# Two score maps of a differential head: issue order of the score matmuls and of their maxima

## The chip, the cores and the metric

One core of a Trainium2 chip runs the whole program in one launch. The metric is the device time of one execution in microseconds. The engines that matter here are TensorE (PE for matmuls, PEld for its weight loads), VectorE (DVE) and ScalarE (ACT).

## The reference, cut to what matters

One step of an encoder layer: a projection, two groups of attention heads that read the same stream (8 latent heads, 4 differential heads), an output projection, and a mixture of experts. The change is in the differential heads. Each has two score maps with 64 channels each; both go through a softmax, and the second is subtracted from the first with a weight lambda:

```python
def diff_core(q, k, v, lam, mask):
    s = jnp.einsum('bqhcd,bkhcd->bchqk', q, k).astype(jnp.float32) * DIFF_SCALE
    if mask is not None:
        s = jnp.where(mask, s, -jnp.inf)
    p = jax.nn.softmax(s, axis=-1)
    a = (p[:, 0] - lam * p[:, 1]).astype(v.dtype)
    return jnp.einsum('bhqk,bkhe->bqhe', a, v)
```

The mask is causal in chunks of 64 positions: block i of 128 queries sees (i + 1) * 128 keys. There are 8 such blocks of 1024 prompt positions, and one block of 64 sample positions with 320 keys.

## The kernel before, in words

The program runs in stages: projections, attention, output projection with layer norm and routing, experts, final norm. Within attention all 8 latent heads come first and then the 4 differential heads. Each head has 9 tiles (blocks of queries), taken in the order `ORDER = [7, 6, 4, 8, 0, 2, 1, 3, 5]` (line 97). Tile i has (i + 1) * 128 keys, tile 8 is the sample block with 320 keys. Tiles 4 to 7 are called big. Text below writes "tile 7" for the tile with i = 7.

A tile goes through these operations, each a small function that waits on semaphores, works, and increments one:

- `scores` (PE, line 730): q times k into PSUM. A differential tile has two maps. Map m reads partitions 64 m to 64 m + 63 of `hq` and `hk`, so its contraction lies in one half of the array's rows, and writes two PSUM banks of its own, 2 m and 2 m + 1. Up to 512 columns go into one matmul; one f32 matmul shows as two passes (two MATMUL and two LDWEIGHTS records) in the trace. After the last matmul of a map `s_made` is incremented.
- `maxima` (DVE, line 1352): a memset of the masked corner (not for tile 8), then a reduce over the keys that writes the negated maximum `nmax`; it increments `max_done`.
- `exps` (ACT, line 1072): for each map an exponential from PSUM into `pr` and a read of the accumulated row sum; it increments `exp_done`.
- `mix` (DVE, line 1368): waits for both exponentials of a tile and adds the second map, times its weight, to the first.
- `turn_p` (PE, line 749): transposes of the mixed map, 128 keys each, into banks 4 and 5.
- `pT_copy` (ACT line 1086 for the first four blocks, DVE line 1362 for the others of a big tile): PSUM to SBUF.
- `values` (PE, line 767): the transposed map times v, 128 keys a matmul.
- `o_copy` (DVE, line 1378): a reciprocal of the first map's row sum and a scaled copy into `merged`.

The order is written out by hand: each engine has a function `step2` (PE line 780, ACT line 1098, DVE line 1388) that is run once for each tile index k, and each engine does in it its part for several tiles of the sequence. For the differential heads:

- PE: map 0 of the scores of tile k + 3, transposes of k + 1, values of k, map 1 of the scores of k + 3.
- DVE: maximum of map 0 of k + 3, pT copy of k + 1, mix of k + 2, output copy of k, maximum of map 1 of k + 3.
- ACT: pT copy of k + 1, both exponentials of k + 3.

An engine's queue is served in order, so a wait holds up all that stands behind it. In `scores` the wait that frees the PSUM banks is

```python
need(pe, S["exp_done"], a.s + m - 1)
```

where `a.s` is the number of maps ahead of tile a. For a differential tile this means that the exponential of map m of the tile before is done. SP loads the next heads' q, k and v (`load_diff`, line 485) when the values of an earlier head are done.

Of the kernel before, what the change touches and what calls it, by code (L numbers as in the profile page):

```python
# [33 lines left out]
NT = SEQ // P  # L34
# [6 lines left out]
HM, QD, VM = 8, NOPE + ROPE, 64  # L41
# [55 lines left out]
ORDER = [7, 6, 4, 8, 0, 2, 1, 3, 5]  # L97
# [36 lines left out]
def need(eng, sem, value):  # L134

    if not isinstance(value, int) or value > 0:
        eng.wait_ge(sem, value)


def build(nc, a, out):  # L140
    with ExitStack() as ctx:  # L141
# [3 lines left out]
        def sem(name):  # L145
            return ctx.enter_context(nc.semaphore(name))
# [170 lines left out]
        S = {n: sem(n) for n in names}  # L317
# [4 lines left out]
        head_s = [sem(f"head_s{p}") for p in range(2)]  # L322
        samp_s = [sem(f"samp_s{p}") for p in range(2)]
# [17 lines left out]
        def settle(eng):  # L341


            eng.sem_inc(S["settled"], 1)  # L344
# [251 lines left out]
        def _(pe):  # L596
# [130 lines left out]

            def scores(a, maps):  # L730

                R, n0 = a.rows, (SEQ if a.i == NT else 0)
                width = DD if a.diff else QD
                for m in maps:
                    pair = m if a.diff else a.p
                    if m == 0 and a.i == ORDER[0]:
                        pe.wait_ge(head_s[a.hp], 48 * (HM // 2) + 64 * (a.j + 1) if a.diff else 48 * (a.j + 1))
                    if m == 0 and a.i == NT:
                        pe.wait_ge(samp_s[a.hp], 48 * (HM // 2 + a.j + 1) if a.diff else 48 * (a.j + 1))
                    need(pe, S["exp_done"], a.s + m - 1)  # L740
                    if a.i == NT:
                        settle(pe)
                    for c0 in range(0, a.keys, 512):
                        c1 = min(a.keys, c0 + 512)
                        mm = pe.matmul(ps[0:R, 2 * pair + c0 // 512, 0:c1 - c0], hq[a.hp][m * DD:m * DD + width, a.i * P:a.i * P + R],  # L745
                                       hk[a.hp][m * DD:m * DD + width, n0 + c0:n0 + c1], start=True, stop=True)
                    mm.then_inc(S["s_made"], 1)

            def turn_p(a):

                if a.diff:
                    pe.wait_ge(S["mix_done"], a.u - MLA_TILES + 1)
                else:
                    pe.wait_ge(S["exp_done"], a.s + 1)
                for half in range(2 if a.big else 1):
                    if half == 0:
                        need(pe, S["pT_lo"], a.u)
                    else:
                        need(pe, S["pT_hi"], a.bigs)
                    if a.i == NT:  # L760
                        settle(pe)
                    for b in range(4 * half, min(a.blocks, 4 * half + 4)):
                        w = min(P, a.keys - b * P)
                        mm = turn(4 + half, (b % 4) * P, pr[a.p][0][0:a.rows, b * P:b * P + w], a.rows, w)
                    mm.then_inc(S["t_hi" if half else "t_lo"], 1)

            def values(a):
                V = VD if a.diff else VM
                pe.wait_ge(S["o_done"], a.u + 1)
                pe.wait_ge(S["pT_lo"], a.u + 1)  # L770
                if a.big:
                    pe.wait_ge(S["pT_hi"], a.bigs + 1)
                for b in range(a.blocks):
                    w = min(P, a.keys - b * P)
                    vb = NT + b if a.i == NT else b
                    mm = pe.matmul(ps[0:a.rows, 6 + a.p, 0:V], pT[a.p][0:w, b, 0:a.rows], hv[a.hp][0:w, vb, 0:V],  # L776
                                   start=b == 0, stop=b == a.blocks - 1)
                mm.then_inc(S["o_made"], 1)

            def step2(diff, j, k):  # L780


                a, near, b, two, one = (Tile(diff, j, k + n) for n in range(5))
                if one.exists and not one.diff:
                    scores(one, (0,))
                if two.exists and two.diff:
                    scores(two, (0,))
                if near.exists and near.diff:
                    turn_p(near)
                if a.exists:  # L790
                    values(a)
                if two.exists and two.diff:
                    scores(two, (1,))
                if b.exists and not b.diff:
                    turn_p(b)

# [5 lines left out]
            for k in range(-4, 0):  # L802
                step2(False, 0, k)
            with pe.Fori(0, HM // 2 - 1) as j:
                for k in range(PAIR):
                    step2(False, j, k)
            for k in range(PAIR):
                step2(False, HM // 2 - 1, k)
# [135 lines left out]
            for t in range(NT + 1):  # L944
# [3 lines left out]
                for half in range(2):  # L948
                    for k in range(2):
                        mm = pe.matmul(ps[0:R, b + half, :], const[0:R, C_ID:C_ID + R], yy[t][0:R, k, 512 * half:512 * (half + 1)],  # L950
                                       start=k == 0, stop=k == 1)
# [264 lines left out]
        def _(ve_):  # L1216
# [135 lines left out]
            def maxima(a, maps):  # L1352

                for m in maps:
                    pair = m if a.diff else a.p
                    ve_.wait_ge(S["s_made"], a.s + m + 1)
                    sc = ps[0:a.rows, 2 * pair:2 * pair + 2, :].rearrange("p b c -> p (b c)")
                    if a.i < NT:
                        ch(v.memset(sc[0:64, a.keys - 64:a.keys], NEG))
                    v.tensor_reduce(nmax[pair][0:a.rows, :], sc[:, 0:a.keys], AX.X, ALU.max, negate=True).then_inc(S["max_done"], 1)  # L1360

            def pT_copy(a):
                w = a.blocks - 4
                ve_.wait_ge(S["t_hi"], a.bigs + 1)
                ve_.wait_ge(S["o_made"], a.u + 1)
                v.tensor_copy(pT[a.p][:, 4:4 + w, :], ps[:, 5, 0:w * P].rearrange("p (k r) -> p k r", r=P)).then_inc(S["pT_hi"], 1)

            def mix(a):

                R, n = a.rows, a.keys  # L1370
                ve_.wait_ge(S["exp_done"], a.s + 2)
                ch(v.reciprocal(rsum[a.p][0:R, 1:2], psums[a.p6][1][0:R, :]))
                ch(v.scalar_tensor_tensor(out=mixc[a.p][0:R, :], in0=psums[a.p6][0][0:R, :], scalar=rsum[a.p][0:R, 1:2],
                                          in1=neglam[0:R, :], op0=ALU.mult, op1=ALU.mult))
                v.scalar_tensor_tensor(out=pr[a.p][0][0:R, 0:n], in0=pr[a.p][1][0:R, 0:n], scalar=mixc[a.p][0:R, :],  # L1375
                                       in1=pr[a.p][0][0:R, 0:n], op0=ALU.mult, op1=ALU.add).then_inc(S["mix_done"], 1)

            def o_copy(a):

                V = VD if a.diff else VM  # L1380
                col = HM * VM + (2 * a.j + a.hp) * VD if a.diff else (2 * a.j + a.hp) * VM
                ve_.wait_ge(S["exp_done"], a.s + a.maps)
                ch(v.reciprocal(rsum[a.p][0:a.rows, 0:1], psums[a.p6][0][0:a.rows, :]))
                ve_.wait_ge(S["o_made"], 2 + a.u + 1)
                v.tensor_scalar(merged[0:a.rows, a.i, bass.ds(col, V)], ps[0:a.rows, 6 + a.p, 0:V],
                                rsum[a.p][0:a.rows, 0:1], None, ALU.mult).then_inc(S["o_done"], 1)

            def step2(diff, j, k):

                a, b, c, two, one = (Tile(diff, j, k + n) for n in range(5))  # L1390
                if b.exists and b.big and not b.diff:
                    pT_copy(b)
                if one.exists and not one.diff:
                    maxima(one, (0,))
                if two.exists and two.diff:
                    maxima(two, (0,))
                if b.exists and b.big and b.diff:
                    pT_copy(b)
                if c.exists and c.diff:
                    mix(c)  # L1400
                if a.exists:
                    o_copy(a)
                if two.exists and two.diff:
                    maxima(two, (1,))

            ve_.sem_inc(S["o_done"], 2)
            for k in range(-4, 0):
                step2(False, 0, k)
# [6 lines left out]
            with ve_.Fori(0, HM // 2 - 1) as j:  # L1415
                ch.enter(j, PAIR - 2 + PAIR)
                for k in range(PAIR):
                    step2(False, j, k)
            ch.leave(HM // 2 - 1)
            for k in range(PAIR):  # L1420
                step2(False, HM // 2 - 1, k)
# [394 lines left out]
```

## Time and profile before

| | |
|---|---|
| median of 3 runs | 1299.16 us (1298.9 to 1299.76) |
| span of the profiled execution | 1295.3 us |
| PE busy | 1170.6 us (90%) |
| DVE busy | 549.1 us (42%) |
| ACT busy | 346.3 us (27%) |
| mean granted clock of PE | 0.947 |
| score matmuls (line 745), busy | 156.1 us, 416 passes |
| differential heads, from about 524 to 657 us | 133 us |

The span is the time from the first to the last instruction of one execution that was taken with the profiler on; the runs' times are those of whole executions. Busy shares are over the whole span. Matmuls are pipelined and their ends are modelled, so a record of PE is longer than the time until the next can start. The granted clock is the share of 2.4 GHz at which PE ran.

### The profile page before, as it was taken

To read this page: it belongs to the slowest core of one execution; us is meant where nothing else is said; L and a number is where in the kernel's file an instruction comes from. 1 tells how busy PE (TensorE), PEld (TensorE's weight loads), DVE (VectorE), ACT (ScalarE), POOL (GpSimd) and SP (SyncE) were. 2 spreads that over 40 slices of the span, in tenths; PEclk is the share of its full clock that TensorE was granted. 3 is DMA by queue.
4 is the path that set the end of the run, shared out by engine and by line. 5 is a ranking of instruction groups with operands and counts; after the bars stand their busy time and mean duration, and the time that the engine had idled before them with its cause. 6 is when DMAs were issued, how large, how long until landed. Compare 5 with 4: busy or idle time off the path is not lost. (4 is left out here: it accounts for less than half of the span.)

```text
span 1295.3 us, 16601 instructions
## 1 busy us (share of the span) xinstructions
PE 1170.6 (90%) x5385; PEld 793.8 (61%) x5385; DVE 549.1 (42%) x1494; ACT 346.3 (27%) x787; POOL 199.5 (15%) x210
## 2 busy tenths in 40 slices
PE   5799999999599999999969999459999999999881
PEld 4588888888287878666648887334444444444330
DVE  2422222222256565788856787712211112221166
ACT  2312222222145454555542221101111111111111
POOL 0100000000061000000012432211111111111147
PEclk9799999999899999999979988679999999999986
DMA  8612222222791313111021111357999998889082
GB/s 274 204 39 87 87 87 86 86 79 70 183 339 41 79 39 100 61 60 61 1 71 50 66 65 52 111 181 272 340 353 339 322 331 304 307 312 320 25 316 98
DMA packets 174089, 204.02 MB, mean 158 GB/s; under 512 B 46032, under 2 KB 143760, under 8 KB 174032
## 3 DMA queue, kind: packets, MB, share of 16 engines
q1 hardware_dynamic: 164240, 185.42, 44.5%
q0 software_dynamic: 9792, 17.88, 3.7%
q8 instruction: 31, 0.51, 0.2%
q14 instruction: 26, 0.21, 0.1%
HBM read 171.75 MB, written 47.23 MB: 169 GB/s over the span
## 5 line engine op out<-in xcount | busy, mean ns | idle before, releaser
L902 PE MATMUL ps<-wgu,hgT 128*128 128x512 f32 x512 | 226.9, 596 | 1.5 <-DVE hgT L1561 1.5
L745 PE MATMUL ps<-hk,hq 64*128 64x512 f32 (+9 forms) x416 | 156.1, 502 | 8.5 <-DMA hv<-v_d 4.0
L902 PEld LDWEIGHTS ps<-wgu,hgT 128*128 128x128 f32 x512 | 95.4, 191 | 110.3 <-issue 110.3
L629 PE MATMUL ps<-w_in_sb,xT 128*128 128x512 f32 (+2 forms) x360 | 134.2, 373 | 9.5 <-DVE w_in_rest L1290 9.5
L629 PE MATMUL ps<-w_in_sb,xTl 128*128 128x512 f32 (+2 forms) x360 | 128.8, 358 | 0.0
L776 PEld LDWEIGHTS ps<-hv,pT 128*128 128x128 f32 (+2 forms) x936 | 115.3, 190 | 21.1 <-issue 8.8
L629 PE MATMUL ps<-w_in_rest,xT 128*128 128x512 f32 (+2 forms) x360 | 127.8, 355 | 0.0
L1083 ACT ACTIVATE pr<-ps,nmax 128x1024 f32<-128x1024 f32 (+5 forms) x144 | 102.7, 713 | 84.1 <-DVE nmax L1360 69.2
L776 PE MATMUL ps<-hv,pT 128*128 128x64 f32 (+5 forms) x936 | 121.3, 274 | 0.0
L920 PE MATMUL ps<-wdn,hidT 128*128 128x512 f32 x256 | 115.3, 593 | 1.1 <-DVE hidT L1573 1.1
L1360 DVE TENSOR_REDUCE nmax<-ps 128x1 f32<-128x1024 f32 (+5 forms) x144 | 104.3, 726 | 8.6 <-PE ps L745 4.2
L1567 DVE TENSOR_TENSOR hid<-sil,ps 128x256 f32<-128x256 f32 x32 | 13.5, 421 | 206.0 <-ACT sil L1184 206.0
L745 PEld LDWEIGHTS ps<-hk,hq 96*128 96x128 f32 (+3 forms) x416 | 63.8, 184 | 58.0 <-issue 38.6
L629 PEld LDWEIGHTS ps<-w_in_sb,xT 128*128 128x128 f32 x360 | 69.0, 192 | 20.9 <-DVE w_in_rest L1290 10.1
L629 PEld LDWEIGHTS ps<-w_in_rest,xT 128*128 128x128 f32 x360 | 69.2, 192 | 11.7 <-issue 2.2
L920 PEld LDWEIGHTS ps<-wdn,hidT 128*128 128x128 f32 x256 | 46.2, 190 | 47.7 <-issue 46.4
L629 PEld LDWEIGHTS ps<-w_in_sb,xTl 128*128 128x128 f32 x360 | 68.9, 191 | 9.5
L599 PE MATMUL ps<-const,pr 128*128 128x128 f32 (+2 forms) x468 | 71.0, 278 | 2.9 <-DVE pr L1375 2.9
L958 ACT ACTIVATE pT<-ps 128x512 f32<-128x512 f32 (+2 forms) x120 | 53.8, 459 | 72.0 <-PE ps L599 71.9
L1724 POOL DMA_INDIRECT pair_d<-y,tab x32 | 32.3, 1009 | 252.8 <-DVE y L1579 244.2
L1184 ACT ACTIVATE sil<-ps 128x256 f32<-128x256 f32 x32 | 12.3, 384 | 205.9 <-PE ps L902 205.9
L599 PEld LDWEIGHTS ps<-const,pr 128*128 128x128 f32 (+2 forms) x468 | 52.9, 147 | 20.1 <-issue 9.1
(178 smaller groups left out, 1534.1 us busy)
## 6 DMA issues: line engine op xcount, KB each, us to landing
wgu<-in_w_exp_gate SPq DMA_DIRECT2D x32, 1024.0 KB, 7.3
wgu<-in_w_exp_up SPq DMA_DIRECT2D x32, 1024.0 KB, 10.6
wdn<-in_w_exp_down SPq DMA_DIRECT2D x32, 1024.0 KB, 13.6
yy<-pair_d SPq DMA_DIRECT2D x8, 1024.0 KB, 12.5
w_in_raw<-in_w_in SPq DMA_DIRECT2D x3, 2048.0 KB, 10.2
x_in<-in_x_prompt SPq DMA_DIRECT2D x8, 512.0 KB, 3.2
w_raw<-in_w_out SPq DMA_DIRECT2D x1, 4096.0 KB, 14.9
xr<-in_x_prompt SPq DMA_DIRECT2D x8, 512.0 KB, 3.3
```

Of the source, the lines that this page charges most:

```text
L599: return pe.transpose(ps[0:n, bank, col:col + R], src, const[0:R, C_ID:C_ID + R])
L629: mm = pe.matmul(ps[:, bank, 0:n], x[p][:, k, :].bitcast(F32R), w[:, k, c0:c0 + n].bitcast(F32R), start=k == 0 and i == 0, stop=k == KD - ...
L745: mm = pe.matmul(ps[0:R, 2 * pair + c0 // 512, 0:c1 - c0], hq[a.hp][m * DD:m * DD + width, a.i * P:a.i * P + R], hk[a.hp][m * DD:m * DD + ...
L776: mm = pe.matmul(ps[0:a.rows, 6 + a.p, 0:V], pT[a.p][0:w, b, 0:a.rows], hv[a.hp][0:w, vb, 0:V], start=b == 0, stop=b == a.blocks - 1)
L902: mm = pe.matmul(ps[:, p, :], hgT[p][:, k, :], wgu[w][:, k, :], start=k == 0, stop=k == KD - 1)
L920: mm = pe.matmul(ps[:, 5 + half, :], hidT[p][:, k, :], wdn[s % SLOTS][:, k, 512 * half:512 * (half + 1)], start=k == 0, stop=k == 1)
L958: return nc.scalar.activation(dst, src, ACT.Copy, scale=1.0 if scale is None else scale)
L1083: nc.scalar.activation(pr[a.p][m][0:a.rows, 0:a.keys], sc, ACT.Exp, bias=nmax[pair][0:a.rows, :], accum_out=psums[a.p6][m][0:a.rows, :]).t ...
L1184: nc.scalar.activation(sil[p][:], ps[:, p, 0:FE], ACT.Silu).then_inc(S["silu_done"], 1)
L1360: v.tensor_reduce(nmax[pair][0:a.rows, :], sc[:, 0:a.keys], AX.X, ALU.max, negate=True).then_inc(S["max_done"], 1)
L1567: v.tensor_tensor(hid[p][:], sil[p][:], ps[:, p, FE:2 * FE], ALU.mult).then_inc(S["hid_done"], 1)
L1724: g.indirect_dma_start(pair_d, bass.IndirectOffsetOnAxis(ap=tab[s][:, 1:2], axis=0), y[p][:], None, bounds_check=2 * TOK - 1, oob_is_err=F ...
```

## The change

`scores` loses its argument `maps` and issues all maps of a tile at one place. Its loop over chunks of 512 columns is now the outer one and the loop over the maps the inner one. Ahead of both stands one wait. `step2` of PE calls it once a tile, ahead of the transposes and the values; the second call behind the values is gone. On DVE both maxima stand where the first one stood, and the one at the end of the step is gone.

```diff
-            def scores(a, maps):
+            def scores(a):
 
                 R, n0 = a.rows, (SEQ if a.i == NT else 0)
                 width = DD if a.diff else QD
-                for m in maps:
-                    pair = m if a.diff else a.p
-                    if m == 0 and a.i == ORDER[0]:
-                        pe.wait_ge(head_s[a.hp], 48 * (HM // 2) + 64 * (a.j + 1) if a.diff else 48 * (a.j + 1))
-                    if m == 0 and a.i == NT:
-                        pe.wait_ge(samp_s[a.hp], 48 * (HM // 2 + a.j + 1) if a.diff else 48 * (a.j + 1))
-                    need(pe, S["exp_done"], a.s + m - 1)
-                    if a.i == NT:
-                        settle(pe)
-                    for c0 in range(0, a.keys, 512):
-                        c1 = min(a.keys, c0 + 512)
+                if a.i == ORDER[0]:
+                    pe.wait_ge(head_s[a.hp], 48 * (HM // 2) + 64 * (a.j + 1) if a.diff else 48 * (a.j + 1))
+                if a.i == NT:
+                    pe.wait_ge(samp_s[a.hp], 48 * (HM // 2 + a.j + 1) if a.diff else 48 * (a.j + 1))
+                need(pe, S["exp_done"], a.s + a.maps - 2)
+                if a.i == NT:
+                    settle(pe)
+                for c0 in range(0, a.keys, 512):
+                    c1 = min(a.keys, c0 + 512)
+                    for m in range(a.maps):
+                        pair = m if a.diff else a.p
                         mm = pe.matmul(ps[0:R, 2 * pair + c0 // 512, 0:c1 - c0], hq[a.hp][m * DD:m * DD + width, a.i * P:a.i * P + R],
                                        hk[a.hp][m * DD:m * DD + width, n0 + c0:n0 + c1], start=True, stop=True)
-                    mm.then_inc(S["s_made"], 1)
+                        if c1 == a.keys:
+                            mm.then_inc(S["s_made"], 1)
...
                 if one.exists and not one.diff:
-                    scores(one, (0,))
+                    scores(one)
                 if two.exists and two.diff:
-                    scores(two, (0,))
+                    scores(two)
                 if near.exists and near.diff:
                     turn_p(near)
                 if a.exists:
                     values(a)
-                if two.exists and two.diff:
-                    scores(two, (1,))
...
                 if two.exists and two.diff:
-                    maxima(two, (0,))
+                    maxima(two, (0, 1))
                 if b.exists and b.big and b.diff:
                     pT_copy(b)
                 if c.exists and c.diff:
                     mix(c)
                 if a.exists:
                     o_copy(a)
-                if two.exists and two.diff:
-                    maxima(two, (1,))
```

## Rows read from the trace of the kernel before

**Rows 1.** Busy us (x) of PE, PEld, DVE, ACT, POOL, clock, DMA by stretch.

```profile
524.00:657.00 133.00, 129.44 (x671) 82.19 (x669) 117.52 (x328) 69.13 (x182) 0.00 (x0) 1.00 0.14 45
...
562.30:595.80 33.50, 32.88 (x170) 20.83 (x169) 30.06 (x84) 17.47 (x47) 0.00 (x0) 1.00 0.19 59
```

**Rows 2.** Waits between engines in that head: us in total, times, longest.

```profile
ACT pr L1083 <- DVE nmax L1360: 16.0, 11, 2.2
...
PEld ps L745 <- ACT pr L1083: 3.3, 6, 0.8
...
DVE ps L1359 <- PE ps L745: 1.3, 3, 0.5
...
DVE merged L1385 <- PE ps L776: 0.3, 1, 0.3
...
DVE rsum L1372 <- ACT pr L1083: 0.2, 1, 0.2
```

**Rows 3.** Timeline of tile 7's map 0: start, duration, engine, line, idle before.

```profile
587.70 0.29 PEld L745 LDWEIGHTS ps<-hk,hq 64*128 64x128 f32 x2 [0.20 <-issue]
...
589.61 0.66 PE L599 MATMUL ps<-const,pr 128*128 128x128 f32 x4
589.76 0.11 DVE L1359 MEMSET ps<- 64x64 f32 x1 [0.52 <-PE ps L745]
589.91 1.22 DVE L1360 TENSOR_REDUCE nmax<-ps 128x1 f32<-128x1024 f32 x1
...
590.10 0.61 PE L776 MATMUL ps<-hv,pT 128*128 128x128 f32 x4
...
591.17 1.11 ACT L1083 ACTIVATE pr<-ps,nmax 128x1024 f32<-128x1024 f32 x1 [0.27 <-DVE nmax L1360]
...
592.42 0.18 PEld L745 LDWEIGHTS ps<-hk,hq 64*128 64x128 f32 x1 [0.63 <-ACT pr L1083]
```

**Rows 4.** Timeline of PE: tile 2's map 1 beside tile 1's map 0.

```profile
577.58 0.91 PE L745 MATMUL ps<-hk,hq 64*128 64x384 f32 x4
...
578.42 0.33 PE L599 MATMUL ps<-const,pr 128*128 128x128 f32 x1
```

**Rows 5.** Groups by shape in that head: busy us, mean ns, idle before.

```profile
L1385 DVE TENSOR_SCALAR merged<-ps,rsum 128x128 f32<-128x128 f32 x8 | 2.8, 351 | 0.5 <-PE ps L776 0.3
L1360 DVE TENSOR_REDUCE nmax<-ps 128x1 f32<-128x1024 f32 x2 | 2.4, 1224 | 0.1
...
L1373 DVE SCALAR_TENSOR_TENSOR mixc<-psums,rsum,neglam 128x1 f32<-128x1 f32 x8 | 1.8, 220 | 0.3
...
L1375 DVE SCALAR_TENSOR_TENSOR pr<-pr,mixc,pr 128x896 f32<-128x896 f32 x1 | 1.2, 1152 | 0.0
L1372 DVE RECIPROCAL rsum<-psums 128x1 f32<-128x1 f32 x8 | 1.2, 155 | 0.3 <-ACT pr L1083 0.2
...
L1375 DVE SCALAR_TENSOR_TENSOR pr<-pr,mixc,pr 128x640 f32<-128x640 f32 x1 | 0.9, 885 | 0.0
...
L1366 DVE COPY pT<-ps 128x512 f32<-128x512 f32 x1 | 0.7, 680 | 0.0
...
L1360 DVE TENSOR_REDUCE nmax<-ps 128x1 f32<-128x128 f32 x2 | 0.6, 291 | 0.1
...
L1366 DVE COPY pT<-ps 128x384 f32<-128x384 f32 x1 | 0.5, 540 | 0.0
...
L1083 ACT ACTIVATE pr<-ps,nmax 128x1024 f32<-128x1024 f32 x2 | 2.2, 1113 | 2.3 <-DVE nmax L1360 2.3
...
L1083 ACT ACTIVATE pr<-ps,nmax 128x128 f32<-128x128 f32 x2 | 0.7, 360 | 1.4 <-DVE nmax L1360 1.4
```

**Rows 6.** Routing in the next stage: timeline of PE, then busy time by stretch.

```profile
731.76 1.97 PE L851 MATMUL ps<-w_r_sb,hT 128*128 128x36 f32 x16 [0.24 <-ACT hT L958]
...
731.40:734.40 3.00, 2.76 (x24) 2.60 (x23) 1.75 (x5) 1.41 (x3) 1.38 (x3) 1.00 0.53 178
734.40:737.80 3.40, 3.40 (x10) 2.63 (x9) 3.33 (x6) 0.00 (x0) 1.40 (x1) 0.50 0.00 0
```

## The prediction

> **What bounds the kernel now.** I first cut the span into stages. The differential heads take 133 us (524 to 657 us) of 1295.3 us, at full granted clock; nothing outside them changes except a few steps where the latent heads hand over [rows 1]. They run 4 heads of 9 tiles. One whole head, from the second map of tile 6 to the second map of tile 6 of the next head, is the stretch from 562.3 to 595.8 us: 33.5 us, in which PE counts 32.9 busy, VectorE 30.1 and ScalarE 17.5 [rows 1]. Read alone, this says "PE bound, VectorE close behind". But ends of matmuls are modelled and the two row groups are counted as one engine, so I looked at who waits for whom. VectorE waits for other engines only 1.8 us of the 33.5 (1.3 on scores, 0.3 on values, 0.2 on an exponential) [rows 2]; the rest of its idle time lies inside its own chains. So whatever PE saves, this head can shrink by some 1.8 us before VectorE has no wait left. ScalarE waits 16.0 us for maxima [rows 2], which is no cost now: it has the time.
>
> The timeline around tile 7 (1024 keys) shows the loop that paces a big step [rows 3]. Scores of map 0 are issued at 587.7; the memset on them starts at 589.76, the reduce at 589.91 (1.22 us), the exponential at 591.17 (1.11 us), and at 592.42, with the accumulator read behind the exponential, PE loads the weights of tile 6's map 0, which waited for exactly that. 4.7 us, and tile 6 comes 4.7 us after tile 7. Map 1 goes through the same chain half a step later, with its own wait: two interleaved chains, each with **one** maximum in it.
>
> **The change, part by part.**
>
> *The wait.* Today map m of a tile waits for the exponential of map m of the tile before. After the change one wait ahead of both maps asks for exp_done of `a.s + a.maps - 2 = a.s`: both exponentials of the tile before. For the latent heads (`maps` = 1) it is `a.s - 1`, as now, with the same instructions: costed at nothing. Behind this wait on PE's queue stand the transposes of the next tile and the values of the one after, which are ready earlier; VectorE's pT copy and output copy and ScalarE's pT copy wait for those.
>
> *The maxima.* Both now follow each other on VectorE ahead of pT copy, mix and output copy. No instruction is added or removed: 208 score matmuls (two passes each, 416), 72 + 72 maxima. No DMA and no queue of SP or POOL is moved; the head loads wait for the values and get more time.
>
> *The scores.* Side by side, both maps take what one takes. That row groups run at the same time is visible already: at 577.58 the second map of tile 2 (2 passes of 384 columns) and the first of tile 1 (2 of 256) together take 0.91 us, and transposes start 0.84 us after them [rows 4]. The longer map alone is 0.11 for the weights, 2 x 0.32, and a tail of 0.17: 0.92. So I take 0.11 + n/600 us for both maps of n keys (1.82 for 1024). Here a rule speaks against it. The Trainium skill, "TensorE: Matmul & The Clock Gate", Part 3, "The mechanism", calls matmuls strict FIFO in start and end: a pass of map 1 could then start only once map 0's second pass has started. By that rule the group of rows 4 would have taken 1.02 us or more (0.43 until the other tile may start, 2 x 0.21, the tail), and the sum would grow as under the FIFO rival below; 0.91 does not bear it out.
>
> *The chain.* Now one loop holds a tile: scores, max 0, max 1, exp 1, next scores. Exp 0 runs beside max 1. Its terms: scores 0.11 + n/600; from the last pass to the memset 0.24 (2.06 from weight load at 587.70 to memset, less 1.82); per map 0.15 for the memset and its hand-over (589.76 to 589.91 [rows 3]) plus a reduce that is linear between 0.291 at 128 and 1.224 at 1024 [rows 5], so 0.158 + 0.00104 n; exp likewise 0.25 + 0.00084 n [rows 5]; hand-overs and accumulator read 0.18 (0.04 from the end of the reduce, 591.13, to 591.17; 0.14 from the end of the exponential, 592.28, to 592.42 [rows 3]). Sum: 1.40 + 0.0046 n, without the two memsets (0.30 less) for tile 8. For 1024 that is 6.1 us against 4.7 now: the difference is one memset and reduce, 1.37. By tile, in order 7, 6, 4, 8, 0, 2, 1, 3, 5: 6.1, 5.5, 4.3, 2.6, 2.0, 3.2, 2.6, 3.7, 4.9. Sum 34.9 us a head. The old chain, with one maximum, sums to 27.2: it leads only in the big steps.
>
> *VectorE's queue.* Where a small tile follows a big one, the chain is not last. Behind max 1 of tile 4 stand the pT copy of 7 (0.68), the mix of 6 (0.155 + 0.22 + 1.15 with gaps, 1.55) and an output copy (0.155 + 0.35, 0.54), 2.8 us [rows 5], while exp 1, tile 8's scores and the hand-overs need 1.85: 0.9 late. Behind max 1 of tile 8: 0.54 + 1.27 (mix of 640) + 0.54 = 2.35 against 1.25: 1.1 late. One step further 0.2. Backlog 2.2 us a head. In the other steps VectorE is done before the next scores are, because exp 1, the next scores and the hand-overs (3.1 us after tile 7, 2.6 after tile 6) cover it.
>
> *Sum.* 34.9 + 2.2 = 37.1 us a head against 33.5: 3.6 us, 4 heads: 14.4 us. The first head starts on the back of the latent heads, whose last steps keep their order, so I take 13.5. The profiled execution has a span of 1295.3 us, 3.9 under the 1299.16 us median of the runs; what lies around the span does not change, so the forecast is 1299.2 + 13.5, about **1313 us** (span 1309).
>
> *Bounds.* If the backlog hides in PE's and ScalarE's slack, 34.9 - 33.5 = 1.4 a head: +5.6, 1305. If the maps staggered by a pass and every tile paid it (3.0 us a head), +26, 1325.
>
> **The rivals.**
>
> *The clock falls* (1319). PE will stand idle for long: in tile 7's step it has some 3.1 us of work in 6.1 (scores 1.8, transposes of tile 3 and values of tile 1 a little over 0.6 each with their tails [rows 3]), then nothing for 3.0. Now it has no such hole, and the clock is 1.00 throughout. In the stage after it, from 731.4, PE had little but router matmuls of 36 columns for 3 us, and the next 3.4 us ran at a granted 0.50 (1.2 GHz) [rows 6]. If that hit tile 6's scores each time, 1.5 us a head, +6. Against: full passes stand close on both sides of each hole.
>
> *Strict FIFO* (1317). Map 0 keeps its end, map 1 ends a pass later (0.11 to 0.43), mostly under max 0; what is paid is the later transposes, and behind them the pT copy that stands ahead of exp 0 on ScalarE. 0 to 3.0 us a head; I take 1.
>
> *The row groups don't overlap as issued* (1337). Then map 1's first 512 columns (0.85, with weights 0.96) push map 0's second half in 4 tiles: 3.8 us a head; in full, with map 1's passes all paid, 8.2. The middle, 6, gives +24 more. Against it: rows 4.
>
> *PE is the bound after all, and not slower* (1292). If PE's own sum set the step, taking up to half of its score time away would let every step shorten until VectorE binds: its 1.8 us of waits a head, 7 us in all; with the chain half in the way, no change. The point of decision is tile 7's step: the chain must come out at or below today's 4.7 us. For it: 32.9 of 33.5 busy. Against it: the chain in rows 3 already ends on the exponential, not on PE, and a second maximum is added to it by the new wait.
>
> **How the numbers follow.** Forecast 0.66, clock 0.10, FIFO 0.06, no overlap 0.06, not slower 0.12. The range 1304 to 1326 takes in the first three with the bounds and leaves out 0.18. A measurement here can tell about 0.2% (2.6 us) from no change. Of the 0.12 I give half to faster and half to no change; all other cases are slower, 0.88.
>
> **What would show it.** Right: a head of about 37 us; 6.1 us from tile 7's scores to tile 6's, with memset, reduce, memset, reduce and the second exponential in between; PE's wait for the exponentials (3.3 us a head, at its weight loads [rows 2]) grown to some 10; VectorE waiting about 5 us a head for scores instead of 1.3; VectorE's busy time unchanged. Both maps of 1024 in about 2.0 us from first start to modelled end. Wrong: a step of tile 7 under 5 us, a granted clock under 1.00 between 524 and the end of the heads, 8 score passes of tile 7 over 2.4 us, or VectorE still within 2 us of waits a head.

## The result and the profile after

The changed kernel took 1321.31 us (median of 4 runs, 1316.37 to 1325.54) against 1299.03 us (1293.3 to 1299.76): a ratio of 1.017, 95% interval 1.0124 to 1.0216. It is slower, as forecast, and inside the range; but by some 22 us where 13.5 were worked out, and the interval (16 to 28 us) does not reach down to that.

Most of it lies in the differential heads. From the first score of theirs to the last output copy the kernel before took 143.4 us in its profiled execution (the 133 us of its table leave out both ends), the changed one 166.8 us, 23.4 more. The two spans, 1295.3 and 1323.7 us, differ by 28.4: 3.0 lie ahead of the heads, where PE now waits 1.24 us before the first of their scores, and 2.0 behind them, in stages that the change leaves alone. The profiled execution of the changed kernel was the longest of its four, so its parts are read as parts of that execution. Busy time by stretch for the changed kernel, those heads first and then three single heads, each from tile 6's scores to tile 6's scores (us; busy PE, PEld, DVE, ACT, POOL with instruction counts; granted clock; DMA):

```profile
523.63:690.42 166.79, 124.65 (x706) 84.99 (x706) 120.79 (x341) 74.17 (x186) 0.00 (x0) 0.85 0.12 36
...
609.29:651.49 42.20, 31.66 (x169) 20.22 (x169) 29.77 (x84) 18.33 (x46) 0.00 (x0) 0.78 0.15 47
569.41:609.29 39.88, 29.50 (x169) 19.82 (x170) 29.78 (x84) 18.24 (x46) 0.00 (x0) 0.88 0.16 49
529.70:569.41 39.71, 29.81 (x163) 20.54 (x163) 28.99 (x80) 18.27 (x46) 0.00 (x0) 0.82 0.16 50
```

Against one head of before [rows 1]: VectorE's work is the same (29.8 and 30.1 us), ScalarE's nearly, and a head takes 40 to 42 us instead of 33.5. Two things differ: every engine stands idle more, and the clock, 1.00 there, is 0.78 to 0.88 here.

The waits of the first of those heads (us in total, times, longest):

```profile
ACT pT L957 <- PE ps L599: 22.6, 9, 4.2
DVE ps L1358 <- PE ps L745: 10.8, 7, 3.1
PE ps L745 <- ACT pr L1082: 9.0, 6, 2.6
PEld ps L745 <- ACT pr L1082: 8.6, 5, 2.8
...
ACT pr L1082 <- DVE nmax L1359: 0.8, 4, 0.2
...
DVE merged L1384 <- PE ps L777: 0.2, 1, 0.2
```

In [rows 2] VectorE waited 1.3 us a head for scores; now it waits 10.8, PE's scores wait about 9 for the exponentials, and ScalarE's waits for maxima are down from 16.0 to 0.8, because the pT copy ahead of the exponentials now waits 22.6 us for PE's transposes instead. PE waits for ScalarE, VectorE for PE, and in the timeline below each exponential starts right behind its maximum on VectorE: one loop.

Tile 7 of the changed kernel (timeline: start, duration, engine, line, idle before), to be read beside [rows 3]:

```profile
563.34 1.99 PE L745 MATMUL ps<-hk,hq 64*128 64x512 f32 x8 [1.58 <-ACT pr L1082]
...
565.38 0.11 DVE L1358 MEMSET ps<- 64x64 f32 x1 [1.64 <-PE ps L745]
565.52 1.22 DVE L1359 TENSOR_REDUCE nmax<-ps 128x1 f32<-128x1024 f32 x1
...
566.75 0.11 DVE L1358 MEMSET ps<- 64x64 f32 x1
566.78 1.11 ACT L1082 ACTIVATE pr<-ps,nmax 128x1024 f32<-128x1024 f32 x1 [0.23 <-DVE nmax L1359]
566.90 1.23 DVE L1359 TENSOR_REDUCE nmax<-ps 128x1 f32<-128x1024 f32 x1
...
568.16 1.11 ACT L1082 ACTIVATE pr<-ps,nmax 128x1024 f32<-128x1024 f32 x1 [0.17 <-DVE nmax L1359]
...
569.41 0.50 PEld L745 LDWEIGHTS ps<-hk,hq 64*128 64x128 f32 x4 [3.24 <-ACT pr L1082]
569.41 3.36 PE L745 MATMUL ps<-hk,hq 64*128 64x512 f32 x8 [3.05 <-ACT pr L1082]
```

All eight passes of 1024 keys take 1.99 us (1.82 and a tail). Then memset, reduce, memset, reduce, the second exponential, and tile 6's scores after 6.07 us: the worked chain of 6.1. PE has stood idle for 3.05 us, and what follows shows the other part: tile 6's scores, fewer columns, take 3.36 us. The granted clock over that moment in the same kernel:

```profile
566.40:569.40 3.00, 0.00 (x0) 0.00 (x0) 2.89 (x6) 2.56 (x5) 0.00 (x0) 0.84 0.00 0
569.41:573.00 3.59, 3.59 (x10) 1.49 (x11) 0.63 (x5) 0.00 (x0) 0.00 (x0) 0.50 0.00 0
```

No PE work for 3 us, and the scores after it at 0.50, the lower level (1.2 GHz).

Tile 6 is not the only place. In the next head tile 3's four passes took 1.81 us at a mean clock of 0.59 (1.13 us at 1.00 a head earlier), though PE had stood idle for no more than 0.8 us at a time over the 12 us before. The eight passes of the tile 7 that followed took 3.47 us instead of 1.99:

```profile
632.97 1.81 PE L745 MATMUL ps<-hk,hq 64*128 64x512 f32 x4 [0.68 <-ACT pr L1082]
...
643.92 3.47 PE L745 MATMUL ps<-hk,hq 64*128 64x512 f32 x8 [1.56 <-ACT pr L1082]
```

### The profile page after: what moved, and what is told of

It reads as the page before. It is cut to its first block and busy times, and to the rows that moved or that the text cites. A ratio compares the mean times of both kernels' runs of the same rounds, so it can differ in the third digit from the quotient of the medians.

```text
span 1323.7 us, 16597 instructions
## 1 busy us (share of the span) xinstructions
PE 1161.6 (88%) x5385; PEld 792.7 (60%) x5385; DVE 548.4 (41%) x1494; ACT 349.6 (26%) x787; POOL 199.5 (15%) x210
## 5 line engine op out<-in xcount | busy, mean ns | idle before, releaser
L745 PE MATMUL ps<-hk,hq 96*128 96x512 f32 (+9 forms) x416 | 134.7, 564 | 45.2 <-ACT pr L1082 38.2
L777 PEld LDWEIGHTS ps<-hv,pT 128*128 128x128 f32 (+2 forms) x936 | 118.7, 195 | 21.5 <-issue 9.2
L777 PE MATMUL ps<-hv,pT 128*128 128x64 f32 (+5 forms) x936 | 124.4, 278 | 0.0
L1082 ACT ACTIVATE pr<-ps,nmax 128x1024 f32<-128x1024 f32 (+5 forms) x144 | 102.5, 713 | 30.1 <-DVE merged L1384 13.9
L745 PEld LDWEIGHTS ps<-hk,hq 96*128 96x128 f32 (+3 forms) x416 | 53.8, 202 | 81.6 <-issue 43.7
L1564 DVE TENSOR_TENSOR hid<-sil,ps 128x256 f32<-128x256 f32 x32 | 13.5, 421 | 206.0 <-ACT sil L1183 206.0
L599 PE MATMUL ps<-const,pr 128*128 128x128 f32 (+2 forms) x468 | 75.1, 289 | 3.8 <-DVE pr L1374 3.8
L599 PEld LDWEIGHTS ps<-const,pr 128*128 128x128 f32 (+2 forms) x468 | 55.8, 154 | 24.6 <-issue 13.3
```

The costliest lines, as they stand in the source:

```text
L599: return pe.transpose(ps[0:n, bank, col:col + R], src, const[0:R, C_ID:C_ID + R])
L1082: nc.scalar.activation(pr[a.p][m][0:a.rows, 0:a.keys], sc, ACT.Exp, bias=nmax[pair][0:a.rows, :], accum_out=psums[a.p6][m][0:a.rows, :]).t ...
L1564: v.tensor_tensor(hid[p][:], sil[p][:], ps[:, p, FE:2 * FE], ALU.mult).then_inc(S["hid_done"], 1)
```

## The experiments

My theory after the result: the joint wait closes a loop that holds both maxima (14 us at full clock, as worked out), and the clock that falls in PE's holes adds the rest. Rivals: the places of scores or maxima cost the time; the alternation costs it; the chain is longer than worked out and the clock costs nothing. Since the clock of other stages moves the total by some us, the stage of the differential heads is compared as well.

**Own waits.** All of the change but the joint wait (and so, no alternation):

```diff
-                need(pe, S["exp_done"], a.s + a.maps - 2)
...
-                for c0 in range(0, a.keys, 512):
-                    c1 = min(a.keys, c0 + 512)
-                    for m in range(a.maps):
+                for m in range(a.maps):
+                    need(pe, S["exp_done"], a.s + m - 1)
...
+                    for c0 in range(0, a.keys, 512):
+                        c1 = min(a.keys, c0 + 512)
```

> The changed kernel, but each map waits for its own map's exponential of the tile before, as in the kernel before; so the maps are issued one after the other (map 0 with all its chunks, then map 1), still at one place ahead of the transposes, and both maxima still follow each other on VectorE. Theory (the joint wait puts the second maximum into the loop): the loop holds one maximum again, a head takes some 34.4 us (33.5 before, 37.1 by the joint loop at full clock), granted clock 1.00 through the heads, 1299 to 1305 us. Rival (the place of the scores ahead of the transposes, or the order of the maxima, costs the time): it stays at 1312 us or more.

1299.13 us, ratio 0.9989 (0.9964 to 1.0013): the slowdown is gone. The heads take 143.6 us. One head at a clock of 1.00, from tile 4's first score to tile 4's first score, of this kernel:

```profile
599.53:633.55 34.02, 30.24 (x170) 20.22 (x170) 29.88 (x84) 17.49 (x47) 0.00 (x0) 1.00 0.19 58
```

and what VectorE waits for in it:

```profile
DVE ps L1358 <- PE ps L745: 2.3, 4, 0.7
...
DVE merged L1384 <- PE ps L777: 0.2, 1, 0.2
```

34.0 us (34.4 expected). Of the two such heads ahead of it one took 34.1 us, the other 36.5 at a clock of 0.92, so a fall of the clock can come without the joint wait too. Scores ahead of the transposes and both maxima side by side cost nothing that can be told. They gain nothing either, though PE counts 30.2 us busy in that head where it counted 32.9 before [rows 1].

**In turn, not alternating.** The joint wait stays; only the order of the matmuls goes back:

```diff
-                for c0 in range(0, a.keys, 512):
-                    c1 = min(a.keys, c0 + 512)
-                    for m in range(a.maps):
+                for m in range(a.maps):
+                    for c0 in range(0, a.keys, 512):
+                        c1 = min(a.keys, c0 + 512)
```

> The changed kernel with its joint wait, but map 0 with all its chunks and then map 1, not alternating. Theory (the two row groups take their passes independently, so the order of issue does not matter): as the changed kernel, 1316 to 1326 us, both maps of tile 7 in 2.0 us at full clock. Rival (matmuls start strictly in order): map 1 of tile 7 could start only three passes of 0.43 us later, the transposes as much, 4 to 8 us more. Rival (the alternation itself costs): 1313 us or less.

1324.34 us, ratio 1.0176 (1.0133 to 1.0218); the interval overlaps the changed kernel's. Scores of tile 7 with the work of PE that follows, and scores of tiles 0, 2 and 1, in this kernel:

```profile
521.66 1.99 PE L745 MATMUL ps<-hk,hq 64*128 64x512 f32 x8 [1.24 <-ACT pr L1082]
523.59 0.66 PE L777 MATMUL ps<-hv,pT 128*128 128x64 f32 x4
...
585.78 0.49 PE L745 MATMUL ps<-hk,hq 64*128 64x128 f32 x4
588.47 0.92 PE L745 MATMUL ps<-hk,hq 64*128 64x384 f32 x4
591.63 0.70 PE L745 MATMUL ps<-hk,hq 64*128 64x256 f32 x4 [0.77 <-ACT pr L1082]
```

Tile 7's eight passes take 1.99 us here too, though four passes of map 0 stand ahead of map 1's first. As ends are modelled, the next start says more: PE's next work begins 1.93 us after tile 7's first pass, 1.91 in the changed kernel. Here each row group takes its passes as they come, and the order of issue between the groups does not matter. A strict order would have taken three passes of 0.43 longer, 3.3 us. The heads took 170.3 us, 3.5 more than the changed kernel's, at a clock of 0.86. The steps at full clock are as long in both (tile 7's 6.07 us, tile 0's 2.69 and 2.68), so the 3.5 us are not the order's; where the clock fell differs between the two executions.

**PE kept busy.** The changed kernel with matmuls whose results nobody reads in PE's holes, ahead of the scores of tiles 7, 6, 4 and 5:

```diff
+                if two.exists and two.diff and one.exists:
+                    if a.exists:
+                        pe.wait_ge(S["o_done"], a.u + 2)
+                    for _ in range({7: 2, 6: 4, 4: 2, 5: 2}.get(one.i, 0) if a.exists else 0):
+                        pe.matmul(ps[:, 7 - a.p, 0:384], const[:, 0:P], const[:, 0:384], start=True, stop=True)
```

> The changed kernel, and ahead of the waits of tiles 7, 6, 4 and 5 PE gets 2, 4, 2 and 2 matmuls of 384 columns whose results nobody reads (0.64 us each at full clock), in the PSUM bank of the values of the tile before, behind a wait for its output copy that is over by then. Theory (chain of 37.1 us a head, the rest of the slowdown is the clock that falls in PE's holes): granted clock 1.00 through the heads, head 37.1 us, 1311 to 1316 us, some 8 us under the changed kernel. Rival (the falls cost nothing, the chain is longer than worked out): 1318 us or more with the clock at 1.00. If the extra matmuls are not hidden: above 1321 us.

1310.35 us, ratio 1.0072 (1.0047 to 1.0098): about 11 us under the changed kernel. The heads take 157.8 us, 9.0 less than there and 14.4 more than before. Two of its heads, and PE's timeline around the start of the second (line 797 is the added work):

```profile
563.78:602.03 38.25, 33.01 (x189) 21.41 (x189) 29.78 (x84) 18.35 (x46) 0.00 (x0) 0.96 0.16 51
...
602.03:639.17 37.14, 31.53 (x189) 20.69 (x189) 29.77 (x84) 18.49 (x46) 0.00 (x0) 1.00 0.17 53
```

```profile
595.96 1.99 PE L745 MATMUL ps<-hk,hq 64*128 64x512 f32 x8 [1.12 <-ACT pr L1087]
598.81 2.75 PE L797 MATMUL ps<-const 128*128 128x384 f32 x8
602.03 1.77 PE L745 MATMUL ps<-hk,hq 64*128 64x512 f32 x8 [0.47 <-ACT pr L1087]
```

The second head shown, at a clock of 1.00, takes 37.14 us, and so does one other; 37.1 was worked out. The first head shown had a fall left, at tile 3's scores, and took 1.1 us more. Tile 6's scores take 1.77 us, not 3.36, and start 6.07 us after tile 7's, as ever: the added work is hidden. So chain and clock are two costs, in these executions 14.4 (with the fall that was left) and 9.0 us of the heads' 23.4. In whole runs the clock's part is no smaller than the chain's: 11 us between the medians of this kernel and the changed one, against 9 (0.72%) for the chain.

**One hole filled.** The same, with the added matmuls ahead of tile 6 alone:

```diff
-                    for _ in range({7: 2, 6: 4, 4: 2, 5: 2}.get(one.i, 0) if a.exists else 0):
+                    for _ in range({6: 4}.get(one.i, 0) if a.exists else 0):
```

> The changed kernel with four of the extra matmuls of 384 columns, ahead of tile 6's scores alone, where the hole is longest; tiles 7, 4 and 5 get none. Theory of the prediction (the clock falls for tile 6's hole): granted clock 1.00 nearly throughout, near the kernel with all holes filled, 1309 to 1315 us. Rival (each of the holes ahead of tiles 5, 7, 6 and 4 can bring it down): falls are left around tiles 5 and 7, between the two, 1314 to 1320 us.

1323.82 us, ratio 1.0175 (1.0139 to 1.0211): by the median nothing gained. But its six runs fall into two groups: four of 1323.3 to 1325.5 us, with a mean granted clock of 0.933 to 0.935, and two of 1313.8 and 1314.8, with 0.944 and 0.942. The profiled one is of the first group. PE's timeline in one head of it, tiles 7, (added work), 6 and 4:

```profile
640.83 3.61 PE L745 MATMUL ps<-hk,hq 64*128 64x512 f32 x8 [2.39 <-ACT pr L1087]
645.33 2.75 PE L797 MATMUL ps<-const 128*128 128x384 f32 x8
648.49 1.77 PE L745 MATMUL ps<-hk,hq 64*128 64x512 f32 x8 [0.41 <-ACT pr L1087]
654.09 1.95 PE L745 MATMUL ps<-hk,hq 64*128 64x512 f32 x8 [2.13 <-ACT pr L1087]
```

Tile 6's scores are at full clock (1.77), but tile 7's take 3.61 instead of 1.99, after a wait of 2.39 us, and tile 4's 1.95 instead of 1.35. By the median both theories missed: the first expected 1309 to 1315, the rival at least a part; the two lower runs lie in the first's range. In the profiled execution the heads' mean clock rose from 0.85 to 0.89 and their time did not fall (167.4 us). What is shown is that tile 6's hole alone is not the cause in most runs; why the falls that are left can cost as much as all of them did, and why two runs escaped it, is open.

**One row group.** The changed kernel with both maps on channels 0 to 63, so that map 1 is a copy of map 0:

```diff
-                        mm = pe.matmul(ps[0:R, 2 * pair + c0 // 512, 0:c1 - c0], hq[a.hp][m * DD:m * DD + width, a.i * P:a.i * P + R],
-                                       hk[a.hp][m * DD:m * DD + width, n0 + c0:n0 + c1], start=True, stop=True)
+                        mm = pe.matmul(ps[0:R, 2 * pair + c0 // 512, 0:c1 - c0], hq[a.hp][0:width, a.i * P:a.i * P + R],
+                                       hk[a.hp][0:width, n0 + c0:n0 + c1], start=True, stop=True)
```

> The changed kernel, but both maps read channels 0 to 63, so both use the same row group; the second map is then a copy of the first, which changes the output. Theory (in the changed kernel the row groups run side by side): both maps of tile 7 take 3.5 us instead of 1.8, a head some 6 us more at full clock, 1330 to 1345 us in all, less what a busier PE saves of the clock. Rival (the row groups do not overlap when issued alternately): no change, 1316 to 1326 us.

The total of 1730.94 us says nothing: other attention values route the experts differently, and the expert stage makes a second sweep (1024 gate and up passes instead of 512, 452 us busy instead of 227), which I had not thought of. So neither range can be held against it. The heads can be read. Tile 3 at a clock of 1.00, this kernel:

```profile
565.35 1.98 PE L745 MATMUL ps<-hk,hq 64*128 64x512 f32 x4 [0.34 <-ACT pr L1082]
```

and the changed one:

```profile
593.21 1.13 PE L745 MATMUL ps<-hk,hq 64*128 64x512 f32 x4 [0.67 <-ACT pr L1082]
```

1.98 against 1.13 us: 0.11 + 4 x 0.43 against 2 x 0.43, with the tail. The row groups do run side by side, and the scores are half as long. The whole stage of this kernel:

```profile
523.47:740.65 217.18, 193.69 (x706) 122.90 (x706) 122.71 (x341) 70.38 (x186) 0.00 (x0) 0.69 0.09 27
```

217 us at a mean clock of 0.69; how much is the serial passes and how much the clock can't be told from it.

**The wait alone.** The kernel before, with map 0 waiting for the other map's exponential too:

```diff
-                    need(pe, S["exp_done"], a.s + m - 1)
+                    need(pe, S["exp_done"], a.s + a.maps - 2 if m == 0 else a.s)
```

> The kernel before with nothing changed but the wait: map 0 also waits for the exponential of map 1 of the tile before. Theory (the cost is the loop that the joint wait closes, and what stands in it): here the loop also holds the values ahead of map 1's scores and VectorE's pT copy, mix and output copy ahead of map 1's maximum, so it is longer than in the changed kernel: some 53 us a head at full clock, +75 us, and more with the clock that falls, 1375 to 1420 us. Rival (the wait adds one maximum to the loop wherever it stands): 1311 to 1322 us. Rival (the wait is hidden, the moved scores and maxima cost the time): 1299 us.

1459.68 us, ratio 1.1247 (1.1194 to 1.13). One line costs 160 us where the scores and maxima stand as before. The range was missed upwards. The loop now runs through nearly all work of a step, as in tile 4's: map 0's scores; transposes and values; map 1's scores; its exponential, behind its maximum; and only then tile 8's scores, 10.1 us after tile 4's, in part at the lower clock (4.4 in the changed kernel at full clock):

```profile
622.33 2.50 PE L745 MATMUL ps<-hk,hq 64*128 64x512 f32 x4 [2.50 <-ACT pr L1083]
...
629.01 1.34 PE L745 MATMUL ps<-hk,hq 64*128 64x512 f32 x4
...
631.44 0.79 ACT L1083 ACTIVATE pr<-ps,nmax 128x640 f32<-128x640 f32 x1 [3.66 <-DVE nmax L1360]
...
632.42 1.30 PE L745 MATMUL ps<-hk,hq 64*64 64x320 f32 x2 [2.07 <-issue]
```

The heads in this kernel:

```profile
522.36:821.29 298.93, 233.48 (x706) 139.28 (x706) 122.85 (x341) 75.56 (x186) 0.00 (x0) 0.61 0.06 20
```

299 us at a clock of 0.61; 218 had been expected at full clock (143.4 + 75), and the clock and what else lies in the rest came to more than the range had allowed. The split was not measured.

**What bounded the kernel before.** More work on VectorE, then on PE, in the kernel before:

```diff
+                for _ in range(2 if a.diff else 0):
+                    ch(v.tensor_scalar(merged[0:a.rows, a.i, bass.ds(col, V)], ps[0:a.rows, 6 + a.p, 0:V],
+                                       rsum[a.p][0:a.rows, 0:1], None, ALU.mult))
```

> The kernel before, and every differential tile's output copy on VectorE is written three times instead of once, each waiting for the one ahead (some 0.4 us each, 0.8 us a tile, 29 us over 36 tiles). Theory (in the kernel before VectorE has the least to spare, 1.8 us of waits a head): most of it shows, +20 to +29 us, 1319 to 1328 us. Rival (PE bounds the heads): VectorE's slack takes it, under +10 us.

1321.5 us, ratio 1.0182 (1.0126 to 1.0238).

```diff
+                for _ in range(4 if a.diff else 0):
+                    w = min(P, a.keys)
+                    pe.matmul(ps[0:a.rows, 6 + a.p, 0:V], pT[a.p][0:w, 0, 0:a.rows], hv[a.hp][0:w, NT if a.i == NT else 0, 0:V],
+                              start=True, stop=True)
```

> The kernel before, and ahead of every differential tile's values PE multiplies its first block four times more into the same bank, overwritten afterwards (4 x 0.22 us, 0.9 us a tile, 32 us over 36 tiles). Theory (PE is counted busy but has room in most steps): a good third of it shows, +8 to +16 us, 1307 to 1315 us. Rival (PE bounds the heads): nearly all of it, +28 us or more.

1314.97 us, ratio 1.0108 (1.0051 to 1.0165). The heads of the one with more VectorE work,

```profile
520.25:692.67 172.42, 156.31 (x707) 100.71 (x706) 147.38 (x416) 71.77 (x188) 0.00 (x0) 0.86 0.11 35
```

and of the one with more PE work:

```profile
522.39:681.94 159.55, 157.24 (x995) 116.29 (x994) 122.57 (x344) 71.33 (x188) 0.00 (x0) 1.00 0.12 37
```

Of the 29 us more worked out for VectorE 22 show, of the 32 for PE 15, about half. The heads grow by 29.1 and 16.2 us, the first at a clock of 0.86, so part of its growth is the clock's. In the second VectorE's output copies wait 14.9 us for the values, 4.0 before: PE's added work shows in part as a longer wait of VectorE. Neither engine alone bounds the heads: VectorE has less to spare, PE not much more.

## Why the prediction was right, and where not

*The wait and the chain.* Shown. With the wait taken back the slowdown is gone (own waits); with it, tile 7's step is 6.07 us for 6.1, and a head at full clock is 37.14 for 37.1. VectorE's wait for scores, forecast at about 5 us a head, is 5.7 with PE kept busy and 10.8 where the clock falls. That the heads' 14.4 us with PE kept busy equal the sum before it was trimmed to 13.5 is in part luck, as a fall of 1.1 us is in them; in whole runs that kernel was 0.72% slower, 9 us, between 6 and 13, a little under the 13.5. Behind the heads its profiled execution took 628.6 us where the kernel before took 631.3, which is part of that difference.

*The scores.* Shown: 1.99 us for both maps of 1024, the row groups independent. The Trainium skill's strict FIFO ("TensorE: Matmul & The Clock Gate", Part 3, "The mechanism") does not hold for two row groups here: in turn or alternating, eight passes took 1.99 us. The gain of it, 0.85 us already in tile 3, is real and hidden: the kernel before overlapped the second map of a tile with the first of the next [rows 4], and the loop now ends elsewhere.

*VectorE's queue.* The backlog was not tested by itself, but the steps of a head at full clock (PE kept busy) show it. These are the scores of tiles 4, 8, 0 and 2, with the values that stand between them:

```profile
607.55 1.35 PE L745 MATMUL ps<-hk,hq 64*128 64x512 f32 x8 [0.75 <-ACT pr L1087]
...
612.09 0.76 PE L745 MATMUL ps<-hk,hq 64*64 64x320 f32 x4 [0.83 <-ACT pr L1087]
...
613.90 1.95 PE L777 MATMUL ps<-hv,pT 128*128 128x128 f32 x16
615.78 0.49 PE L745 MATMUL ps<-hk,hq 64*128 64x128 f32 x4
...
616.81 1.73 PE L777 MATMUL ps<-hv,pT 128*128 128x128 f32 x14
618.46 0.92 PE L745 MATMUL ps<-hk,hq 64*128 64x384 f32 x4
```

The steps are 4.5, 3.7 and 2.7 us where the chain alone gives 4.3, 2.6 and 2.0: 2.0 us more, of the 2.2 worked out. But the scores of tiles 0 and 2 start right behind values on PE, without a wait, and the sum had no term for those. So the backlog is right in its total, less so in what makes it, and agreement to 0.04 us a head is in part luck.

*The clock.* This is the step that failed. It stood as a rival with 0.10, one that would come instead of the forecast and cost 6 us through tile 6's scores. It came in every head that was read, on top of the chain, and cost 9.0 us of the heads in the profiled executions, 11 between the medians. A granted clock under 1.00 in the heads was one of the prediction's own signs of being wrong. Its argument against ("full passes stand close on both sides of each hole") counted for nothing, and its place was too narrow: the clock fell at tiles 3 and 7 as well, and filling tile 6's hole alone left the median where it was. The term belonged into the sum, since the same working that lengthened the steps showed the holes. That 1321 lies inside the range is luck: the upper end, 1326, stood there for maps staggered by a pass, which did not come; the clock as priced gave 1319.

*VectorE as the next bound.* The rival on the other side, 7 us at most to gain, was not tested by itself, but own waits speaks against it: PE counts 2.6 us less busy in a head there, and the head is no shorter. That PE was not the bound is half right: it takes up half of what is added to it.

## What to carry to other kernels

When two waits on a double buffer are joined into one, add up the loop that the wait closes, with every operation of both halves in it, before counting what the engine saves. Then look at the holes that the longer steps leave on PE and put the lower clock into the sum, not beside it. And a stage in which two engines have little to spare, as here, may gain nothing from relieving one of them.

## What was not expected of the hardware

- With holes of 0.9 to 3.1 us ahead of the scores of the big tiles the mean granted clock of the heads was 0.85, with matmuls in most of them 0.97 (0.99 in the kernel before). With tile 6's hole alone filled it was 0.89, and the median was no better.
- The clock also fell at tile 3's scores (632.97 us), where PE had not stood idle for more than 0.8 us at a time since 616.3; with the holes of the big tiles filled one such fall was left.
- In the kernel with one row group PE counts 193.7 us busy of 217.2 and the mean clock was 0.69; in the kernel before 137.5 of 143.4 and 0.99. The kernel with more busy time ran at the lower clock; what made the difference was not separated.
